# Eight modulation dot products taken in the mixing chunks and not in the merging of attention and convolution

## What was changed

The eight dot products of g2 leave the loop that merges the branches, where two stood behind each of the first four merges, and stand in the loop over the mixing chunks, two ahead of each update of x. The wait for all of them and the addition of the bias to g2 move behind that loop. ScalarE's squares of x for the second norm are written to a region of `arena` and no longer to `hT`, two of whose halves hold tiles of w_mod, and ScalarE no longer waits for the dot products before it squares.

```diff
-        ctx_squares = region(KT, 0)
+        ctx_squares, x_squares = region(KT, 0), region(KT, 40 * T)
...
-            norm_sum()
+            norm_sum(x_squares)
...
             def square_x(norm):
-                square(xT, x_part, 0)
+                square(xT, x_part, 0, dst=x_squares)
                 sqrt(norm)
...
             round_next()
-            act.wait_ge(tile_used, len(DOT_TILES))
             square_x(2)
...
                 if g < 4:
                     V.tensor_tensor(flat(merged[:, sl, :]), banks[:, g, :], flat(sg_a[:, sl, :]),
                                     ALU.mult).then_inc(mix_read, 1)
-                    dot_tile()
-                    dot_tile()
                     if g % 2:
                         low_next()
...
             for g in range(4):
+                dot_tile()
+                dot_tile()
                 dve.wait_ge(mix_made, 9 + g)
...
                 ins.then_inc(x_part, 1)
                 if g == 0:
                     low_next()
-                    dve.wait_ge(tile_used, len(DOT_TILES))
-                    gates = mod[:, 5 * KT:6 * KT, 0]
-                    step.mark(V.tensor_tensor(gates, gates, vcol[:, V_BMOD + 5 * KT:V_BMOD + 6 * KT], ALU.add))
+            dve.wait_ge(tile_used, len(DOT_TILES))
+            gates = mod[:, 5 * KT:6 * KT, 0]
+            step.mark(V.tensor_tensor(gates, gates, vcol[:, V_BMOD + 5 * KT:V_BMOD + 6 * KT], ALU.add))
             norm_inverse(2)
```

## The computation

```python
sh1, sc1, g1, sh2, sc2, g2 = [m[:, None, :] for m in adaln_params(c, w_mod, b_mod)]   # silu(c) @ w_mod + b_mod
...
y_attn = windowed_attention(q, k, v, kc, vc, sink) @ w_attn_out
y_conv = conv_branch(gb, gcv, u, conv_w, w_conv_out)
x = x + g1 * ((sigmoid(ga) * y_attn + sigmoid(gv) * y_conv) @ w_mix_out)
h2 = rmsnorm(x, n2) * (1 + sc2) + sh2
x = x + g2 * peer(h2, pw_q, p_keys, p_u, p_v)
```

## Where the time went without the edit

| | before |
|---|---|
| median of 3 runs | 1649.19 us (1646.65 to 1656.75) |
| the profiled execution | 1661.62 us, span 1659.8 us |
| PE (TensorE) busy | 1451.8 us, 87% of the span |
| DVE (VectorE) busy | 1077.7 us, 65% |
| ACT (ScalarE) busy | 772.0 us, 47% |
| POOL (GpSimd) busy | 287.6 us, 17% |
| loads of w_mod tiles, 0.5 MB | 5.0 us to land in arena, 4.6 us in hT (medians) |

### Profiler output for the unedited kernel

How to read it: one execution, slowest core, us unless ns; L and a number is a source line. 1 busy time by engine, 2 the same in 40 slices (tenths; PEclk the granted TensorE clock), 3 DMA queues, 4 the chain that set the end, 5 groups by cost and what they waited for, 6 DMA issues and landing times.

```text
span 1659.8 us, 22349 instructions
## 1 busy us (share of the span) xinstructions
PE 1451.8 (87%) x8076; PEld 1082.5 (65%) x8076; DVE 1077.7 (65%) x2183; ACT 772.0 (47%) x1641; POOL 287.6 (17%) x292
## 2 busy tenths in 40 slices
PE   7999978699997778777778798899999897999997
PEld 3889977354442223222222498789999786899997
DVE  4768674667666667766765575437777765377774
ACT  3555522344444444444443534535555646355553
POOL 0011101354444434444434000000000000000000
PEclk9999989799999999999999999589999997999997
DMA  9456644999999999999999544024555340245451
GB/s 391 172 200 232 243 163 140 403 427 427 426 427 426 427 427 427 427 427 426 428 426 427 216 148 152 1 77 178 180 182 189 132 153 1 102 178 177 178 182 69
DMA packets 62433, 432.26 MB, mean 260 GB/s; under 512 B 7056, under 2 KB 7568, under 8 KB 12048
## 3 DMA queue, kind: packets, MB, share of 16 engines
q0 software_dynamic: 41472, 285.23, 41.4%
q1 hardware_dynamic: 20160, 145.37, 24.1%
q10 hardware_dynamic: 720, 0.62, 0.1%
HBM read 430.15 MB, written 1.05 MB: 260 GB/s over the span
## 4 chain that ended last, share of the span: by engine, by line
PE 50%; DMA 18%; ACT 7%; DVE 5%; issue 2%; POOL 0%; ACTq 0%; POOLq 0%; DVEq 0%; SPq 0%
PE banks L630 19%; DMA arena<-in_peer_uv,experts 15%; PE banks L985 15%; PE banks L1089 7%; PE banks L834 2%; ACT diag L1378 2%; DVE wlow L1565 2%; PE banks L804 1%; PE banks L662 1%; DMA tok_a<-in_peer_uv,experts 1%; PE banks L684 1%; ACT scores L1244 1%; ACT whigh L1131 1%; PE banks L788 1%; ACT L1370 1%
## 5 line engine op out<-in xcount | busy, mean ns | idle before, releaser
L985 PE MATMUL banks<-arena,diag 128*128 128x512 f32 x824 | 395.4, 612 | 94.5 <-ACT diag L1378 94.5
L985 PEld LDWEIGHTS banks<-arena,diag 128*128 128x128 f32 x824 | 145.2, 190 | 334.8 <-ACT diag L1378 212.7
L2065 DVE CUSTOM_DVE_ANT_0 arena<-arena,scores 128x1024 f32<-128x1024 f32 x206 | 252.6, 1226 | 169.1 <-DMA arena<-in_peer_uv,experts 161.3
L1565 DVE TENSOR_TENSOR wlow<-wring,whigh 128x1024 fp32r<-128x1024 f32 x234 | 275.7, 1220 | 106.2 <-ACT whigh L1131 106.1
L1131 ACT ACTIVATE whigh<-wring 128x1024 fp32r<-128x1024 f32 x234 | 233.9, 1048 | 134.6 <-DMA wring<-in_w_qkv_a 35.4
L1527 POOL DMA_INDIRECT arena<-in_peer_uv,experts x206 | 216.6, 1052 | 360.9 <-PE banks L985 272.0
L630 PE MATMUL banks<-f_high,whigh 128*128 128x256 f32 x720 | 206.6, 287 | 15.4 <-DVE f_low L1601 10.0
L630 PE MATMUL banks<-f_low,whigh 128*128 128x256 f32 x720 | 205.3, 285 | 0.0
L630 PE MATMUL banks<-f_high,wlow 128*128 128x256 f32 x720 | 205.3, 285 | 0.0
L1370 ACT ACTIVATE dots<-dots 128x1 f32<-128x1 f32 x256 | 51.6, 201 | 286.7 <-DVE dots L2065 286.4
L630 PE MATMUL banks<-a_high,whigh 128*128 128x256 f32 x528 | 158.5, 300 | 15.5 <-DVE a_low L1573 12.8
(11 more groups left out here) (250 smaller groups left out, 2490.3 us busy)
## 6 DMA issues: line engine op xcount, KB each, us to landing
wring<-in_w_up SPq DMA_DIRECT2D x44, 1024.0 KB
wring<-in_w_down SPq DMA_DIRECT2D x22, 1024.0 KB
wring<-in_w_in SPq DMA_DIRECT2D x17, 1024.0 KB
wring<-in_w_qkv_a SPq DMA_DIRECT2D x12, 1024.0 KB
arena<-in_w_mod SPq DMA_DIRECT2D x8, 1024.0 KB, 15.8
arena<-in_w_mod_t POOLq DMA_DIRECT2D x16, 512.0 KB, 5.0
hT<-in_w_mod_t POOLq DMA_DIRECT2D x16, 512.0 KB, 4.6
wring<-in_peer_w_q SPq DMA_DIRECT2D x8, 1024.0 KB
```

Of the source, the lines that this page charges most:

```text
L985: mm = nc.tensor.matmul(banks[:, 2 + 2 * b + half, :], diag[:, n % DIAGS, :], ring[n % RING][:, D + half * 512:D + (half + 1) * 512], star ...
L1565: V.tensor_tensor(low, w, high.bitcast(F32), ALU.subtract).then_inc(w_split, 1)
L2065: V.tensor_tensor_reduce(out=ring[n % RING][:, 0:D], in0=ring[n % RING][:, 0:D], in1=h2tok[:, b, :], scale=1.0, scalar=0.0, op0=ALU.mult, ...
```

## Forecast, written ahead of the run

Where the change acts, VectorE was taken as the limit, with TensorE waiting for its merged tiles. The terms summed as -8.9 + 0.7 - 1 = -9.2 us, giving 1640 us with a range of 1633 to 1648 us.

## Timing with the edit

The kernel needs nearly the same time, 0.34% less.

The changed kernel took 1651.62 us in the median of 20 runs (1642.58 to 1655.18). The kernel before, timed beside it and together with its first three runs, had a median of 1657.47 us (1646.65 to 1662.71, 20 runs). The ratio is 0.9966, with a 95% interval of 0.9951 to 0.9981. That is 5.6 us less (1657.47 x 0.0034), with bounds of 3.1 and 8.1 us: faster, and under 1%.

A forecast was written before the change was run, and what follows sets the result against it.

The forecast's parts named there:

- The merging gives 8.9 us: In the branch merging, taking out eight dots brings the fourth merged pair, and TensorE's resumption, 8.9 us sooner.
- A clock that falls less gives back 1 us: In the mixing, a shorter TensorE stop lowers its granted clock less and gives back perhaps 1 us.
- The dots hide in the mixing, and cost 0.7 us: Ahead of x's updates, three of four dot pairs hide in VectorE's waits; the last pair's loads cost 0.7 us.
- Everything behind only shifts: After the mixing, everything only shifts by the summed gain of 9.2 us.
- The slower end: Last two loads, among the query weights' loads, land over 10 us late and hold x's last update: about 1653 us.

## Review

### Why the prediction was right or wrong

Faster by less than 1% was forecast and measured, but the time was 1651.6 us where 1640 (1633 to 1648) was given. Two things make up the 11.6 us, the base with 8.3 and the change with 3.3.

**The base.** 8.3 us of it are the starting point. The forecast subtracted 9.2 us from 1649.19 us, the median of three runs. Over 20 runs the kernel before has a median of 1657.47 us. Run to run, the same program scatters over 16 us, and three runs, one of them at 1656.75, did not settle where its middle lies. The range was built around the change and left that out. This step alone carries the forecast to 1648.3 us, past the upper end of the range; the miss in the change alone would have left it inside, at 1643.3 us.

**The change.** 3.3 us are the terms, 9.2 us forecast against 5.9 between the medians (5.6 by the ratio, 3.1 to 8.1). In the traces the gain is 9.4 us where TensorE resumes, 5.9 at the last update of x and 6.5 at the reciprocal of the norm behind it.

- *The merging gives 8.9 us.* Right: TensorE resumed at 222.24 instead of 231.62 us, 9.4 us sooner. This is the main cause of the measured outcome: the eight dots (9.5 us of VectorE) were in front of the merges for which TensorE stood idle, and taking them out brought the mixing forward by that much. Moving the squares and dropping ScalarE's wait alone left the time at 0.9987 (0.9969 to 1.0006) of the kernel before, with VectorE's waits behind the mixing unchanged (4.88 and 3.08 us).
- *A clock that falls less gives back 1 us.* It didn't. TensorE's shorter stop, 3.22 us, still cost it clock: 0.53 from 222 to 224 us, where it resumes, and 0.61 to 226 us; before it was 0.50 from 232 to 234 and 0.60 to 236 us. From its resumption to its last mixing product it took 23.3 us, 23.4 before.
- *The dots hide in the mixing, and cost 0.7 us.* This step failed. They cost about 3 us. The last update of x stood at 249.4 us where TensorE was done at 245.6, 3.8 us behind it (2.95 us when the kernel ran again), and without the late dots and their loads it came at 246.0 us, 0.2 us behind TensorE. Two readings were wrong.

  The first is the room. The forecast set 2.3 us per pair against waits of 3.00 to 4.88 us ahead of each update. In the old trace the wait of 4.88 us ahead of the second update stands in front of the split, where that pair can't go; there is none behind the split, then 2.54 us ahead of the third update and 4.88 ahead of the last. That is 7.4 us for six dots of 6.9 us: room for half a us, if the split is on time.

  The second is the load of the last chunk, kept at its old length. In fact the first two dots release two tile loads at 227.0 and 228.2 us, just ahead of the last mixing chunk at 228.3 us, and it took 9.0 us to land instead of 4.8 (7.0 when the kernel ran again). VectorE's in-order stream stood idle for 9.25 us, its split came 7.1 us ahead of TensorE's end and not 11.3 as before, and behind it lay the split, six dots and three updates in a row. These 4.2 us less the half us of room are what the last update was late.

  Holding the tile loads back until the chunk had landed didn't help (0.9968 of the kernel before): then two dots waited 1.14 and 2.07 us for their tiles. With the tiles loaded well ahead and every dot in its new place, the last update was 0.2 us behind TensorE again, and then those loads held up the second chunk and TensorE's resumption by 1 to 2 us (0.9963).
- *Everything behind only shifts.* Nearly. The last update is 5.9 us sooner, and the reciprocal of the norm 6.5 us (259.20 to 252.73), since the table load of the square root no longer ends in a wait for TensorE. The first gather is 6.2 us sooner (284.01 to 277.83), and the gathers keep their length (672.3 us from there to the next norm before, 671.8 after).
- *The slower end* that was named, the last loads held up among the query weights by over 10 us, did not come; the wait it pointed at was one of 0.2 us between the last two dots in one execution and of 1.01 us ahead of them in another.

A better place was to be had: with the last three pairs each behind the update they had stood in front of, the ratio to the kernel before was 0.9923 (0.9896 to 0.9949), against 0.9966 (0.9951 to 0.9981) for the change. The last update was 0.2 us behind TensorE and the reciprocal came at 249.94 us. The query product behind it ran 7.14 us instead of 9.12, with TensorE's clock at 1.00 and not 0.50 at its start; but without the late dots, with the same norm sums and the same stop of 3.5 us, it ran 8.83 us, its clock at 0.50 from 254 to 256 us, so that part of the gain isn't shown to be the order's.

### What to carry to other kernels

Work moved out of a bottleneck takes its transfers along. When the buffer of the next load is freed by the work itself, the new place decides when that load starts and what it collides with, so a gap in the old trace isn't enough: lay out the loads that it will release beside those already there.

In an in-order stream put what nobody waits for behind what somebody waits for, even when it seems to fit in front: here the same six dots behind the updates instead of ahead of them brought the last update from 3 to 4 us behind TensorE to 0.2 us behind it, with some help from a chunk that landed sooner in that execution.

For a change of half a per cent, three runs of the old kernel are not a base. Forecast the difference, and widen the range of the time by the scatter of the base.

### What the runs showed of the hardware

Most of the scatter between the profiled executions sits in one stretch that no edit touched. From the norm behind the gathers to the one ahead of the second block's first feed-forward part it took 168.1 us in the profile of the kernel before (956.29 to 1124.43), 163.6 in that of the changed kernel (949.64 to 1113.25) and 157.1 when the same changed kernel ran again (951.52 to 1108.64). In the other five profiles it took 157.7, 167.5, 168.1, 168.1 and 168.1 us, and the kernel before shares its 168.1 us with kernels that have the change. Counted without this stretch the span is 1491.7 us before and 1486.0 and 1486.8 us in the two executions of the changed kernel, 5.7 and 4.9 us less, near the 5.9 us between the medians. The windows of 1040 to 1080 us, in that order:

```profile
1040.00:1080.00 40.00, 33.66 (x166) 29.54 (x166) 19.47 (x35) 19.93 (x64) 0.00 (x0) 0.59 0.00 1
```

```profile
1040.00:1080.00 40.00, 35.87 (x224) 33.19 (x225) 13.87 (x29) 18.42 (x58) 0.00 (x0) 0.73 0.00 1
```

```profile
1040.00:1080.00 40.00, 34.62 (x263) 31.92 (x264) 16.53 (x32) 21.50 (x67) 0.00 (x0) 0.89 0.00 1
```

TensorE is busy for 34 to 36 of the 40 us in all three, and does 166, 224 or 263 matmuls in them, at a granted clock of 0.59, 0.73 or 0.89. Here the second attention runs, in short groups of matmuls with waits between. What decides in one execution which clock it gets isn't shown. The two profiles of before and after differ by 3.6 us from the norm behind the gathers to the end (697.5 and 693.9 us), and this stretch, shorter by 4.5 us, is where. The changed kernel alone took 163.6 and 157.1 us for it, so it is a difference between executions and needs no difference between the kernels.
